# Attention scores of two branches in one product per query tile, and the turned probabilities copied by two engines

### Which function is being tuned?

```python
# NSA: q has 16 heads in 4 groups, each group has its own keys and values
logits = einsum('bgrcd,bgckld->bgrckl', q_c, kg) * scale + bias       # selected
p = masked_softmax(logits, mask)
o_sel = einsum('bgrckl,bgckld->bgrcd', p, vg)
logits = einsum('bgrqd,bgkd->bgrqk', q_b, k_b) * scale + bias_w       # window
p = masked_softmax(logits, mask)
o_win = einsum('bgrqk,bgkd->bgrqd', p, v_b)
o = g[0] * o_cmp + g[1] * o_sel + g[2] * o_win
# FoX: 16 heads, one branch
logits = einsum('bhqd,bhkd->bhqk', q_b, k) * scale + decay
o = einsum('bhqk,bhkd->bhqd', masked_softmax(logits, mask), v)
```

### Which lines change?

The NSA scores of both branches of a pair are made together in the even iterations: for each query tile `t` and head `a`, one product against the keys of both branches, 512 columns for `t = 1` (bank `a`) and 256 for `t = 0` (bank `2 + a`). They wait for DVE to be done with the whole pair before. The addends of the logits are read from the new places. In both mixers DVE copies the transposed probabilities of head 0 of the pair alone, and ACT those of head 1, ahead of its other work of the iteration (`second_T`, with a semaphore of its own, `probT_second`). The scores of FoX are as they were.

```diff
                 def heads_hi(k):
                     act.wait_ge(heads_mm, n0 + per * (k + 1))
                     nc.scalar.activation(xhi[:, k, :], ps[:, OB + k % 2, 0:S], ACT.Copy).then_inc(ohi_ready, 1)
+                def second_T(n):
+                    act.wait_ge(probT_mm, n + 1)
+                    if n >= 2:
+                        act.wait_ge(heads_mm, n - 1)
+                    nc.scalar.activation(probT[:, n % 2, 1], ps[:, GB + 1, 0:SCORES], ACT.Copy).then_inc(probT_second, 1)
                 for i in range(EARLY_STAGES[kind], N + LAG + 2):
+                    if LAG <= i < N + LAG:
+                        second_T(n0 + i - LAG)
                     if i >= LAG + 2 and (i - LAG - 1) % per == 0:
                         heads_hi((i - LAG - 1) // per - 1)
...
                         if kind == "nsa":
                             add = bias_at(2 * (n // 2) + a, j0, S - j0, 1)
+                            w = S - j0
+                            scores = ps[:, a if t else 2 + a, w * (n % 2):w * (n % 2) + w]
                         else:
+                            scores = ps[:, 2 * (n % 2) + a, c0:c1]
...
-                            out=prob[b][:, a, c0:c1], in0=ps[:, 2 * (n % 2) + a, c0:c1], in1=add, scale=-1.0, scalar=3e38,
+                            out=prob[b][:, a, c0:c1], in0=scores, in1=add, scale=-1.0, scalar=3e38,
...
-                    nc.vector.tensor_copy(probT[:, b], ps[:, GB:GB + 2, 0:SCORES]).then_inc(probT_ready, 1)
+                    nc.vector.tensor_copy(probT[:, b, 0], ps[:, GB, 0:SCORES]).then_inc(probT_ready, 1)
...
                     def later_transposed(g):
                         dve.wait_ge(probcT_mm, g)
-                        dve.wait_ge(probT_mm, g + 5)
+                        dve.wait_ge(probT_second, g + 5)
...
+                def branch_scores(n):
+                    if n % 2:
+                        return
+                    if n == 0:
+                        for r in range(2):
+                            pe.wait_ge(kx_in[r], 32)
+                        pe.wait_ge(sc_step, 1)
+                    else:
+                        pe.wait_ge(logits_ready, n)
+                    for t in range(TT):
+                        for a in range(2):
+                            h, g = n + a, n // G
+                            k_ = (kN if a == g % 2 else kX)[side(a), :, g // 2, 0:(t + 1) * P]
+                            o_ = ps[:, 2 + a if t == 0 else a, 0:2 * (t + 1) * P].rearrange("p (r n) -> p r n", r=2)
+                            last = mm(o_, qT[side(h), h // 2, t * P:(t + 1) * P], k_, True, True)
+                    last.then_inc(scores_mm, 2)
...
                     pe.wait_ge(prob_ready, n + 1)
                     if n >= 1:
                         pe.wait_ge(probT_ready, n)
+                        pe.wait_ge(probT_second, n)
...
                 def heads(n):
                     b = n % 2
                     pe.wait_ge(probT_ready, n + 1)
+                    pe.wait_ge(probT_second, n + 1)
...
                     if i < N:
-                        scores(n0 + i)
+                        (branch_scores if kind == "nsa" else scores)(n0 + i)
```

More of the change, by code:

```diff
@@ L251, in trunk @@
         rsum_ready, fac_ready, prob_ready = sem("rsum_ready"), sem("fac_ready"), sem("prob_ready")
+        probT_second = sem("probT_second")
         probT_mm, probT_ready, heads_mm = sem("probT_mm"), sem("probT_ready"), sem("heads_mm")
@@ L1528, in side @@
                     return slice(64 * (h % 2), 64 * (h % 2) + 64)
[L1530 to L1536, removed]
                 def values(n, a, t):
@@ L1542, in values @@
                     return vF[:, t, h * DH:(h + 1) * DH]
+                def branch_scores(n):
[14 more added lines that the diff above has]
+                    last.then_inc(scores_mm, 2)
                 def scores(n):
                     b = n % 2
[L1546 to L1550, removed]
+                    if n >= n0 + 2:
                         pe.wait_ge(logits_ready, n - 1)
@@ L1553, in scores @@
                         for a in range(2):
-                            h, k_ = keys(n, a)
-                            if kind == "fox" and t == a == 0:
+                            h = 2 * (n - n0) + a
+                            if t == a == 0:
                                 pe.wait_ge(proj_ready, PROJ0[kind] + 6 + 2 * (h // 4))
                             o_ = ps[:, 2 * b + a, c0:c1]
-                            q_ = qT[side(h), h // 2, :]
-                            last = mm(o_, q_[:, t * P:(t + 1) * P], k_[:, 0:c1 - c0], True, True)
+                            last = mm(o_, qT[side(h), h // 2, t * P:(t + 1) * P], kF[side(a), h // 2, 0:c1 - c0], True, True)
                     last.then_inc(scores_mm, 1)
```

### What does the profiler show before the change?

One profiled execution on the slowest core, in us unless ns is written; L12 is line 12 of the kernel. 1 busy time (PEld: TensorE's weight loads), 2 busy tenths in 40 slices (PEclk: granted clock), 3 DMA queues, 4 the chain that ended last, 5 costly groups with the idle time before them and its releaser, 6 DMA issues.

```text
span 1025.1 us, 14360 instructions
## 1 busy us (share of the span) xinstructions
PE 1011.1 (99%) x5979; PEld 867.2 (85%) x5979; DVE 637.9 (62%) x761; ACT 518.8 (51%) x712; POOL 116.8 (11%) x210
## 2 busy tenths in 40 slices
PE   8999999999999999999999999999999999999997
PEld 7888888897766998888889888888988689888886
DVE  5756555747686765656576655556648776655654
ACT  5544544644565554454465454445546665454442
POOL 0000000312164300000030000001103320000000
PEclk9999999999999999999999999999999999999999
DMA  9767766578203275655656565655675336655651
GB/s 263 257 198 258 234 224 205 164 226 276 94 2 117 89 230 183 204 176 193 201 169 213 198 193 179 204 185 185 206 250 166 120 104 207 203 179 192 202 176 74
DMA packets 138376, 189.58 MB, mean 185 GB/s; under 512 B 7394, under 2 KB 120391, under 8 KB 138312
## 3 DMA queue, kind: packets, MB, share of 16 engines
q1 hardware_dynamic: 133734, 172.83, 52.3%
q0 software_dynamic: 4432, 15.77, 4.7%
q10 hardware_dynamic: 146, 0.07, 0.0%
HBM read 185.99 MB, written 1.09 MB: 182 GB/s over the span
## 4 chain that ended last, share of the span: by engine, by line
PE 92%; DVE 2%; POOL 2%; DMA 1%; ACT 1%; issue 1%; DVEq 0%; POOLq 0%; ACTq 0%
PE ps L1181 89%; PE ps L1571 2%; PE ps L1383 1%; DMA raw<-in_nsa_w_in 1%; POOL ms L417 1%; DVE normed L834 1%; POOL rstd L419 1%; ACT work L550 0%; POOL ms_half L413 0%; DVE res L818 0%; DMA res<-in_x 0%; DVE work L931 0%; DVE probT_buf L950 0%; DVE wlo L785 0%; ACT work L556 0%
## 5 line engine op out<-in xcount | busy, mean ns | idle before, releaser
L777 DVE TENSOR_TENSOR wlo<-raw,whi 128x2048 fp32r<-128x2048 f32 x145 | 332.4, 2293 | 133.6 <-ACT whi L524 133.6
L1181 PE MATMUL ps<-xhl,whi 128*128 128x512 f32 (+1 forms) x1664 | 388.5, 377 | 0.0
L1181 PEld LDWEIGHTS ps<-xhl,whi 128*128 128x128 f32 x1664 | 287.7, 189 | 50.0 <-issue 2.8
L524 ACT ACTIVATE whi<-raw 128x2048 fp32r<-128x2048 f32 x150 | 286.1, 1908 | 32.7 <-DMA raw<-in_fox_w_in 9.8
L1181 PEld LDWEIGHTS ps<-xhl,wlo 128*128 128x128 f32 x1536 | 208.6, 191 | 13.9
L1181 PE MATMUL ps<-xhl,wlo 128*128 128x256 f32 x1536 | 213.7, 283 | 0.0
L1181 PE MATMUL ps<-whi,xhl 128*128 128x256 f32 (+1 forms) x640 | 133.6, 318 | 0.0
L1181 PE MATMUL ps<-whi,hhi 128*128 128x512 f32 x320 | 124.9, 390 | 0.0
L1181 PE MATMUL ps<-wlo,hhi 128*128 128x512 f32 x320 | 124.9, 390 | 0.0
L1181 PE MATMUL ps<-whi,hlo 128*128 128x512 f32 x320 | 124.5, 389 | 0.0
L1181 PEld LDWEIGHTS ps<-whi,xhl 128*128 128x128 f32 x640 | 101.5, 191 | 9.6 <-issue 2.6
(11 more groups left out here) (174 smaller groups left out, 772.8 us busy)
## 6 DMA issues: line engine op xcount, KB each, us to landing
raw<-in_ffn_w_down SPq DMA_DIRECT2D x44, 1024.0 KB, 4.9
raw<-in_ffn_w_gate SPq DMA_DIRECT2D x40, 1024.0 KB, 5.3
raw<-in_ffn_w_up SPq DMA_DIRECT2D x40, 1024.0 KB, 5.4
raw<-in_fox_w_in SPq DMA_DIRECT2D x10, 1024.0 KB, 5.5
raw<-in_nsa_w_in SPq DMA_DIRECT2D x8, 1024.0 KB, 5.5
raw<-in_nsa_w_out SPq DMA_DIRECT2D x4, 1024.0 KB, 5.3
raw<-in_fox_w_out SPq DMA_DIRECT2D x4, 1024.0 KB, 4.9
g_post<-in_norm_g POOLq DMA_DIRECT2D x6, 512.0 KB, 4.1
```

What stands on the lines that cost most here:

```text
L524: nc.scalar.activation(whi[:, u % RING, :], raw_of(u), ACT.Copy).then_inc(w_hi, 1)
L777: nc.vector.tensor_tensor(wlo[:, u % RING, :], raw_of(u), whi[:, u % RING, :].bitcast(F32), ALU.subtract).then_inc(w_lo, 1)
L1181: return nc.tensor.matmul(out_, l, r, start=start, stop=stop)
```

### How fast was the old version?

| what | value |
|---|---|
| median of 3 runs | 1027.2 us (1027.02 to 1027.81) |
| the profiled execution | 1026.97 us, span 1025.1 us |
| PE busy | 1011.1 us, 99% |
| PEld busy | 867.2 us, 85% |
| DVE busy | 637.9 us, 62% |
| ACT busy | 518.8 us, 51% |
| POOL busy | 116.8 us, 11% |
| chain that ended last | PE 92%, DVE 2%, POOL 2%, DMA 1%, ACT 1% |
| granted clock of TensorE | 0.998 of full speed |

### Faster or slower?

About level: a run takes 0.21% more time than it did.

The changed kernel takes 1028.29 us (median of 22 runs, 1027.74 to 1030.23), the kernel before, run beside it, 1026.17 us (22 runs, 1025.46 to 1028.15). The ratio is 1.0021 with a 95% interval of 1.0015 to 1.0026: slower by 2.1 us, between 1.5 and 2.7 us.

A forecast was written before the change was run, and what follows sets the result against it. TensorE was taken to bound the stages touched, with VectorE holding it up only now and then. The sum was 1027.2 - 2.2 - 0.8 - 0.3 + 1.9 + 1.35 = 1027.15 us; forecast 1027.2 us, range 1024.4 to 1030.0 us.

The forecast's parts named there:

- The stalls at the end: End of both mixers: TensorE's next transposes come late behind a 6.35 us chain, costing 1.9 us (FoX) and 1.35 us (NSA).
- merging the scores saves 2.2 us: NSA scores: merged products keep their columns but halve their instructions, saving 0.28 us for each of 8 pairs, 2.2 us.
- The relief by the smaller VectorE copy: NSA stages: VectorE's copy shrinks from 0.95 to about 0.5 us, taking back some 0.8 us of TensorE's waits.
- The products' own saving: NSA scores on TensorE: a pair falls from 1.86 us to about 1.44 us, or 1.54 with the same tail.
- 0.3 us of relief: FoX stages: VectorE's smaller copy takes back 0.3 us of TensorE's waits, with ScalarE nearly as tight as TensorE.
- The strongest way to slower: Products save only 0.5 us, ScalarE's order eats the relief, both stalls come in full: 1029.9 us; slower by over 0.2%: 0.25.

### Why was the prediction wrong?

The prediction said 1027.2 us, no change beside the 1027.2 us of before (a median of three runs); measured were 1028.29 us beside 1026.17 us, slower by 2.1 us (ratio 1.0021, interval 1.0015 to 1.0026).

**The main cause of the loss is ScalarE's order at the end of the two mixers.** In the iteration after the last scores, its copy of the turned probabilities was put ahead of its high part of a weight unit. The copy needs TensorE's transposes, the high part needs nothing from them; VectorE's low part waits for the high part, VectorE's own copy stands behind the low part, and TensorE's next transposes wait for that copy. With the high part put back ahead of the copy and all else of the change kept, the kernel took 1024.70 us beside 1026.02 us of before, and its span was 3.2 us shorter than with the change as it was. With neither new scores nor new copies, and only a wait that holds the high part behind the transposes, the kernel before became 2.8 us slower (ratio 1.0027, interval 1.0016 to 1.0038). The Trainium skill, "TensorE: Matmul & The Clock Gate", section "Architectural detail: the array is 16× 32×32, not 1× 128×128", says that the queues of ScalarE and VectorE are strictly first in, first out. This case agrees: VectorE sat idle for 3.80 us with its copy behind the low part.

**The stalls at the end were foreseen, and sized right.** Predicted: a chain of 6.35 us against 4.45 us (FoX) and 5.0 us (NSA), so 1.9 and 1.35 us. Measured: 6.32 us in both, so 1.87 and 1.33 us. What went wrong is what was set against them.

**The step that failed is "merging the scores saves 2.2 us".** The prediction priced TensorE's products alone, and put at nothing that VectorE gets the scores of a pair later, though it counted VectorE's copies among what TensorE waits for in these stages. The time from the first NSA scores to the transposes of the iteration after the last, each from a profiled execution, shows it:

| kernel | stretch | TensorE's waits in it |
|---|---|---|
| before | 55.45 us | 1.56 us |
| merged scores alone | 55.70 us | 3.45 us |
| split copies alone | 54.58 us | 0.80 us |
| the change: both | 54.70 us | 2.67 us |
| both, VectorE signalled after the first query tile | 53.83 us | 1.84 us |

The third and the last kernel also have the high part back ahead of ScalarE's copy, which bears on what follows this stretch. The products did become cheaper, but TensorE waits 1.9 us more with them, without the split copies and with them alike, so that they gave +0.25 us alone and +0.12 us on top of the copies, in place of -2.2 us. The kernel with the merged scores alone was not faster than before (ratio 1.0007, interval 0.9998 to 1.0015). The relief by the smaller VectorE copy, predicted as 0.8 us, was 0.87 us. So the two terms, 3.0 us together, came to 0.75 us, and the 2.25 us between 3.0 and 0.75 us come from the first term. That is the prediction's error. The distances repeat well: kernels that are alike in this stretch gave 55.45 and 55.45 us, and 54.70 and 54.68 us.

**The products' own saving was also somewhat too large.** Predicted: 0.28 us for each of 8 pairs, 2.2 us. The 0.28 us does not come out of the numbers beside it, since a pair of 1.86 us was the length of the rows and a merged pair of 1.44 us a distance of starts; from start to start a pair was 1.72 us. Measured: 1.49 us instead of 1.72 us, 0.23 us for each of 7 pairs, 1.6 us; the first pair's two stages already stood back to back and took 1.58 us before and 1.56 us after.

**How the merged scores lengthen waits.** Between 285 and 300 us VectorE has the logits, the softmax of the compressed branch and the copy in one row, and TensorE waits for the copy. With scores of one stage, 0.86 us, VectorE starts 0.12 us after they end, 0.98 us after the first product. With those of a pair it starts 1.61 us after the first product, and all that stands behind moves with it: it is idle for 1.66 and 1.23 us before the logits of two neighbouring pairs, where the kernel before had 1.52 us and next to nothing. Letting VectorE begin after the products of the first query tile, 0.75 us after the first product, cut TensorE's waits from 2.66 us (with the high part put back) to 1.84 us and gave the fastest kernel, 1023.92 us beside 1025.94 us of before (ratio 0.9984, interval 0.9975 to 0.9993). So 0.8 us of the waits are shown to come from the late start. Another 0.37 us is the wait for the very first probabilities, 0.95 instead of 0.58 us, which TensorE only reaches earlier: the transposes of what GpSimd makes start 16.31 us after the first scores, where it was 16.29 us. The remaining 0.7 us of the 1.9 us is not taken apart. The coarser wait for the logits of the pair before has no part in it, as TensorE had no idle time ahead of any merged scores.

**FoX before its end.** Predicted: 0.3 us of relief. Measured: 0.15 us (15.23 instead of 15.38 us). A wait of 0.29 us for VectorE's copy went, and one of 0.65 us became one of 0.77 us for ScalarE's, which stands behind a stage's exponentials.

The sum as measured: -0.75 (NSA) - 0.15 (FoX) + 1.33 + 1.87 (the two ends) = +2.3 us, beside 2.1 us by the times. The strongest way to slower that the prediction named came to 1029.9 us, 2.7 us over before, and so lay near the measured loss, but in part by another mechanism. Its two stalls in full came true. Its small saving, 0.5 us, was to come from products bound by their columns, and these did save 1.6 us of TensorE's time; its lost relief was to come from ScalarE's order, and in NSA the relief came in full.

### What carries over to other kernels?

When work moves to an engine that runs its instructions in order, look at what stands behind it there, above all where a stage ends and the order changes: a copy that has to wait must come after work that is ready. Merging products makes them cheaper, but it also moves the first result to the end of the merged block, so price a merge by when the next engine can start, and not by the products alone; where that engine is full, signal the part that it can begin with, in the order in which the products really end. Where a change has two parts, build each alone: here they added up to within 0.13 us, and one of them gave nothing.

### What did the runs show of the hardware?

- Two fp32 products on different halves of the rows (64 rows each) went side by side: with the program order 256, 512 (head 0), 256, 512 columns (head 1), four instructions of 256 columns were in flight 0.40 us after the first began, before any of 512. A signal after head 0 came no earlier than one after both (VectorE started 1.59 us after the first product, and 1.61 us with the other order and one signal). The Trainium skill, "TensorEngine Tiling (Array Packing)", section "Key Properties", says that different tiles of the array can load weights and multiply in parallel; the trace agrees.
- The granted clock fell to 0.50 of full speed, 1.2 GHz, from 256 to 258 us in the profiled run of the kernel before, after TensorE had sat idle for 2.29 us; eight products of 512 columns then took 3.15 us instead of 2.11. The kernel with the split copies alone fell to 0.50 in the same stretch after an idle of 2.24 us. The changed kernel had an idle of 2.20 us at the same place, the kernel with a signal per head one of 2.29 us, and those with the merged scores alone and with only the added wait had 2.44 and 2.42 us, all four without such a fall; so the length of this idle alone does not decide it. Runs of the kernel before near 1026 us show a mean clock of 0.999, those over 1027 us mostly 0.997 to 0.998.
